# Convolution over 514 columns, a Silu gate for the last chunk, and an own order for the tail

## What was changed

The convolution's buffers grow to 514 columns. The taps write their overhang of two columns into columns 512 and 513, GpSimd copies these to hc for the next chunk and clears them (one copy and one clear per step; only the clear in the last chunk of a sequence), and the taps on VectorE wait for that clear. ScalarE's copies into halo and VectorE's four operations that made hc are gone. In the last chunk (u = NU-1) ScalarE applies Silu to the gate, VectorE has no gate operation, GpSimd multiplies Silu's result by the value, and the down projection is added with factor 1.0. The dense work after the last attention gets an order of its own, y_tail: the output projection's norms and transposes of the last chunk stand between the down projection's pieces of the chunk before it, each reload of x1 stands behind the store of the same block, and at the very end the norms of the output blocks stand between the last pieces of the down projection.

```diff
     def y_up(u):
-        st = [("hc", u, 0)] if u % NT else []
+        st = []
...
+    def y_tail():
+
+        p, d = NU - 1, NU - 2
+        st = [("dn", d, 0), ("qo", p, 0), ("dn", d, 1), ("qo", p, 1), ("on", p, 0), ("dn", d, 2), ("on", p, 1), ("otr", p, 0), ("dn", d, 3), ("qo", p, 2),
+              ("otr", p, 1), ("dn", d, 4), ("on", p, 2), ("qo", p, 3), ("dn", d, 5), ("on", p, 3), ("otr", p, 2), ("dn", d, 6), ("otr", p, 3)]
+        st += [("dn", d, i) for i in range(7, 14)]
+        st += [("qe", d, 0), ("dn", d, 14), ("en", d, 0), ("xl", p, 0), ("qe", d, 1), ("dn", d, 15), ("en", d, 1), ("xl", p, 1), ("qe", d, 2),
+               ("en", d, 2), ("xl", p, 2), ("qe", d, 3), ("en", d, 3), ("xl", p, 3)]
+        st += [("op", p, i) for i in range(5)]
+        st += [("qh", p, 0), ("op", p, 5), ("hn", p, 0), ("qh", p, 1), ("op", p, 6), ("htr", p, 0), ("hn", p, 1), ("qh", p, 2), ("op", p, 7),
+               ("htr", p, 1), ("hn", p, 2), ("qh", p, 3), ("htr", p, 2), ("hn", p, 3), ("htr", p, 3)]
+        last = [("dn", p, i) for i in range(13)]
+        for i in range(4):
+            last += [("qe", p, i), ("en", p, i)] + ([("dn", p, 13 + i)] if i < 3 else [])
+        return st + y_up(p) + last
...
-    ORDER += y_dense(NU) + y_up(NU - 1) + y_dense(NU + 1)
+    ORDER += y_tail()
...
-        cg = [arena.take([128, 512], F32) for _ in range(2)]
-        cv = [arena.take([128, 512], F32) for _ in range(2)]
+        cgv = [arena.take([128, 2, 514], F32) for _ in range(2)]
+        cg, cv = ([t_[:, half, :] for t_ in cgv] for half in range(2))
...
# ScalarE
-                    act.activation(out=dst, in_=p[:], func=AF.Identity, scale=cw[:, cj, 2:3], bias=cw[:, cj, 3:4]).then_inc(d_lin)
-                    if T < NT - 1:
-                        if i == 0 and half == 0 and T:
-                            act.wait_ge(d_hc, b * (NT - 1) + T)
-                        act.activation(out=halo[:, cj, :], in_=p[:, 510:512], func=AF.Copy).then_inc(d_hal)
+                    act.activation(out=dst[:, 0:512], in_=p[:], func=AF.Identity, scale=cw[:, cj, 2:3], bias=cw[:, cj, 3:4]).then_inc(d_lin)
...
-                    act.activation(out=th[i % 2], in_=cg[i % 2], func=AF.Tanh, scale=0.5).then_inc(d_th)
+                    if u == NU - 1:
+                        act.activation(out=th[i % 2], in_=cg[i % 2][:, 0:512], func=AF.Silu).then_inc(d_th)
+                    else:
+                        act.activation(out=th[i % 2], in_=cg[i % 2][:, 0:512], func=AF.Tanh, scale=0.5).then_inc(d_th)
...
# VectorE
-                elif kind == "hc":
-                    dve.wait_ge(d_hal, (b * (NT - 1) + T) * NJ * 2)
-                    own.settle(mul(hc[:, :, 0], halo[:, :, 1], cw[:, :, 1]))
-                    own.settle(mul(hc[:, :, 1], halo[:, :, 0], cw[:, :, 0]))
-                    own.settle(mul(hc[:, :, 0], hc[:, :, 0], hc[:, :, 1], ALU.add))
-                    mul(hc[:, :, 1], halo[:, :, 1], cw[:, :, 0]).then_inc(d_hc)
-                    dve.wait_ge(d_hc, b * (NT - 1) + T)
...
                     dve.wait_ge(d_lin, lin_c.at[(u, i, half)])
-                    if T < NT - 1:
-                        dve.wait_ge(d_hal, hal_c.at[(u, i, half)])
-                    own.settle(dve.scalar_tensor_tensor(out=dst[:, 1:512], in0=p[:, 0:511], scalar=w1, in1=dst[:, 1:512], op0=ALU.mult, op1=ALU.add))
-                    ins = dve.scalar_tensor_tensor(out=dst[:, 2:512], in0=p[:, 0:510], scalar=w0, in1=dst[:, 2:512], op0=ALU.mult, op1=ALU.add)
+                    dve.wait_ge(d_hz, u * NJ + i + 1)
+                    own.settle(dve.scalar_tensor_tensor(out=dst[:, 1:513], in0=p[:], scalar=w1, in1=dst[:, 1:513], op0=ALU.mult, op1=ALU.add))
+                    ins = dve.scalar_tensor_tensor(out=dst[:, 2:514], in0=p[:], scalar=w0, in1=dst[:, 2:514], op0=ALU.mult, op1=ALU.add)
                     ins.then_inc(freed(key))
                     if T:
                         is_taken(dve, key)
+                        if half == 0:
+                            dve.wait_ge(d_hc, (b * (NT - 1) + T - 1) * NJ + i + 1)
                         mul(dst[:, 0:2], dst[:, 0:2], hc[:, cj, :], ALU.add).then_inc(done)
-                elif kind == "gt":
+                elif kind == "gt" and u < NU - 1:
...
# GpSimd
-                    pool.wait_ge(d_sg, n + 1)
+                    s = i % 2
+                    gate = cg[s][:, 0:512] if u < NU - 1 else th[s]
+                    if u < NU - 1:
+                        pool.wait_ge(d_sg, n + 1)
+                    else:
+                        pool.wait_ge(d_th, n + 1)
                     wait_conv(pool, u, i, 1)
-                    pool.tensor_tensor(out=gT[:, i, :], in0=cg[i % 2], in1=cv[i % 2], op=ALU.mult).then_inc(d_gt)
+                    pool.tensor_tensor(out=gT[:, i, :], in0=gate, in1=cv[s][:, 0:512], op=ALU.mult).then_inc(d_gt)
+                    if T < NT - 1:
+                        pool.tensor_copy(hc[:, 2 * i:2 * i + 2, :], cgv[s][:, :, 512:514]).then_inc(d_hc)
+                        pool.wait_ge(d_hc, (b * (NT - 1) + T) * NJ + i + 1)
+                    pool.memset(cgv[s][:, :, 512:514], 0.0).then_inc(d_hz)
```

More of the change, by code:

```diff
@@ L244, in build_program @@
     bk = Banks()
-    xseq, sp_c, lks_c, lkz_c, kcp_c, xn_c, gt_c, lin_c, hal_c, ms_c, msv_c, rs_c = (Tally() for _ in range(12))
+    xseq, sp_c, lks_c, lkz_c, kcp_c, xn_c, gt_c, lin_c, ms_c, msv_c, rs_c = (Tally() for _ in range(11))
     xn_slot, xn_before = {}, {}
@@ L365, in build_program @@
             lin_c.add((u, i, 0 if kind == "cg" else 1))
-            if T < NT - 1:
-                hal_c.add((u, i, 0 if kind == "cg" else 1))
         elif kind == "gt":
@@ L447, in build_program @@
         gT = gT_flat.rearrange("p (a b) -> p a b", a=NJ)
-        cg = [arena.take([128, 512], F32) for _ in range(2)]
-        cv = [arena.take([128, 512], F32) for _ in range(2)]
+        cgv = [arena.take([128, 2, 514], F32) for _ in range(2)]
+        cg, cv = ([t_[:, half, :] for t_ in cgv] for half in range(2))
         th = [arena.take([128, 512], F32) for _ in range(2)]
         junk = th[1].bitcast(BF16)
-        halo = arena.take([128, 2 * NJ, 2], F32)
         hc = arena.take([128, 2 * NJ, 2], F32)
@@ L486, in build_program @@
         d_y = sem("d_y")
-        d_lin, d_cg, d_cv, d_th, d_sg, d_gt, d_hc, d_hal = (
-            sem(n) for n in ("d_lin", "d_cg", "d_cv", "d_th", "d_sg", "d_gt", "d_hc", "d_hal"))
+        d_lin, d_cg, d_cv, d_th, d_sg, d_gt, d_hc, d_hz = (
+            sem(n) for n in ("d_lin", "d_cg", "d_cv", "d_th", "d_sg", "d_gt", "d_hc", "d_hz"))
         a_end = []
@@ L961, in scalar_program @@
                         act.wait_ge(d_gt, u * NJ + i - 1)
-                    act.activation(out=dst, in_=p[:], func=AF.Identity, scale=cw[:, cj, 2:3], bias=cw[:, cj, 3:4]).then_inc(d_lin)
-                    if T < NT - 1:
-                        if i == 0 and half == 0 and T:
-                            act.wait_ge(d_hc, b * (NT - 1) + T)
-                        act.activation(out=halo[:, cj, :], in_=p[:, 510:512], func=AF.Copy).then_inc(d_hal)
+                    act.activation(out=dst[:, 0:512], in_=p[:], func=AF.Identity, scale=cw[:, cj, 2:3], bias=cw[:, cj, 3:4]).then_inc(d_lin)
                 elif kind == "gt":
                     wait_conv(act, u, i, 0)
-                    if u * NJ + i >= 2:
+                    if u == NU - 1 and i >= 2:
+                        act.wait_ge(d_gt, u * NJ + i - 1)
+                    elif u * NJ + i >= 2:
                         act.wait_ge(d_sg, u * NJ + i - 1)
@@ L972, in scalar_program @@
                         act.wait_ge(d_ms, squares)
-                    act.activation(out=th[i % 2], in_=cg[i % 2], func=AF.Tanh, scale=0.5).then_inc(d_th)
+                    if u == NU - 1:
+                        act.activation(out=th[i % 2], in_=cg[i % 2][:, 0:512], func=AF.Silu).then_inc(d_th)
+                    else:
+                        act.activation(out=th[i % 2], in_=cg[i % 2][:, 0:512], func=AF.Tanh, scale=0.5).then_inc(d_th)
                 elif kind == "qe":
                     c = 64 + ((u * 4 + i) % 4) * 4
-                    act.wait_ge(d_sg, (u + 1) * NJ)
+                    act.wait_ge(d_gt, (u + 1) * NJ)
                     is_taken(act, (u, "dn", 12 + i))
@@ L1217, in vector_program @@
                         is_taken(dve, key)
+                        if half == 0:
+                            dve.wait_ge(d_hc, (b * (NT - 1) + T - 1) * NJ + i + 1)
                         mul(dst[:, 0:2], dst[:, 0:2], hc[:, cj, :], ALU.add).then_inc(done)
-                elif kind == "gt":
+                elif kind == "gt" and u < NU - 1:
                     dve.wait_ge(d_th, u * NJ + i + 1)
                     s = i % 2
-                    dve.scalar_tensor_tensor(out=cg[s], in0=th[s], scalar=1.0, in1=cg[s], op0=ALU.add, op1=ALU.mult).then_inc(d_sg)
```

(5 more changed lines are left out.)

## The computation

```python
D_MODEL, BATCH, SEQ, D_FF, CONV_WIDTH = 1024, 16, 2048, 2816, 3

def causal_depthwise_conv(h, w, b):          # y[t] = w0*h[t-2] + w1*h[t-1] + w2*h[t] + b, per channel
    y = lax.conv_general_dilated(h, w[:, None, :], window_strides=(1,),
        padding=[(CONV_WIDTH - 1, 0)], dimension_numbers=('NWC', 'WIO', 'NWC'),
        feature_group_count=h.shape[-1])
    return y + b

p = rmsnorm(x, g_mix) @ w_in                              # q, k, v of both attentions
o = concat([rmsnorm(o_sb, g_sb_out), rmsnorm(o_mla, g_mla_out)])   # stick-breaking, latent
x = x + o @ w_out
u = rmsnorm(x, g_ffn) @ w_up                              # (B, S, 2 * D_FF)
u = causal_depthwise_conv(u, conv_w, conv_b)
gate, val = u[..., :D_FF], u[..., D_FF:]
x = x + (jax.nn.silu(gate) * val) @ w_down
return rmsnorm(x, g_final)
```

## Baseline

| what | value |
|---|---|
| median of 3 runs | 2848.22 us (2844.91 to 2864.11) |
| profiled execution, its time | 2835.45 us |
| span of its slowest core | 2833.9 us (cores 2805.8 to 2833.9) |
| busy share PE, ACT, DVE, POOL | 81%, 65%, 54%, 11% |
| last chunk's convolution, first matmul to first matmul of the down projection | 2671.76 to 2785.86 us |
| stretch 2150 to 2200 us (convolution beside attention): PE busy | 49.62 of 50 us |
| stretch 1500 to 1550 us (convolution beside the shortest attention): PE, DVE, ACT busy | 41.66, 40.83, 24.64 us |
| idle time of ACT before its linear part (L962), ended by the product on POOL | 223.8 us of the span |
| output store, issue to landing | 3.0 us (median, 512 KB) |
| load of x, issue to landing | 6.0 us (median, 512 KB) |
| four output stores of the chunk before last, first issued | 2628.58 us |
| first square for the last chunk's second norm | 2654.57 us |
| last DVE normalisation before the last output store, begins / the span ends | 2829.5 / 2833.9 us |

### Its profile

How to read it: one execution, slowest core, us unless ns; L and a number is a source line. 1 busy time by engine, 2 the same in 40 slices (tenths; PEclk the granted TensorE clock), 3 DMA queues, 4 the chain that set the end, 5 groups by cost and what they waited for, 6 DMA issues and landing times.

```text
span 2833.9 us, 64382 instructions; the slowest of 8 cores (2805.8 to 2833.9 us)
## 1 busy us (share of the span) xinstructions
PE 2284.2 (81%) x17568; PEld 1396.4 (49%) x17568; DVE 1519.6 (54%) x3230; ACT 1851.1 (65%) x4368; POOL 306.3 (11%) x355
## 2 busy tenths in 40 slices
PE   4475678868799888898888787989889887898786
PEld 3243344346454565544653464546554454556435
DVE  4323335653567645576448634675557534574573
ACT  2356665566777888786645667677767888783432
POOL 1000002210002100021002100120002100021020
PEclk9697798989999999999999999999999998999898
DMA  7522237947434323342544343444434232243442
GB/s 164 169 65 88 64 92 163 205 114 175 140 116 146 116 89 114 104 133 91 173 142 125 99 136 122 145 136 127 131 109 135 75 111 100 79 128 108 148 128 88
DMA packets 120692, 346.71 MB, mean 122 GB/s; under 512 B 11936, under 2 KB 44448, under 8 KB 120352
## 3 DMA queue, kind: packets, MB, share of 16 engines
q1 hardware_dynamic: 114016, 317.55, 35.3%
q0 software_dynamic: 6336, 25.04, 5.5%
HBM read 306.82 MB, written 60.75 MB: 130 GB/s over the span
## 4 chain that ended last, share of the span: by engine, by line
PE 54%; DVE 12%; issue 11%; ACT 10%; DMA 9%; POOL 2%; ACTq 1%; DVEq 1%; SPq 1%; POOLq 0%
PE pb L778 12%; PE pb L788 11%; PE pb L767 4%; PE pb L723 4%; PE pb L663 3%; PE pb L616 3%; DVE arena L1213 3%; PE pb L631 3%; DVE arena L1214 2%; PE pb L634 2%; POOL arena L1283 2%; PE pb L683 2%; DVE arena L996 2%; DMA b_up<-arena 2%; ACT arena L856 2%
## 5 line engine op out<-in xcount | busy, mean ns | idle before, releaser
L778 PE MATMUL pb<-arena 128*128 128x512 bf16 x2816 | 672.8, 383 | 39.3 <-DVE arena L1214 36.3
L962 ACT ACTIVATE arena<-pb,arena 128x512 f32<-128x512 f32 x352 | 275.6, 783 | 234.9 <-POOL arena L1283 223.8
L778 PEld LDWEIGHTS pb<-arena 128*128 128x128 bf16 x2816 | 258.8, 98 | 342.5 <-issue 81.7
L996 DVE TENSOR_TENSOR arena<-arena 128x512 bf16<-128x512 bf16 (+8 forms) x1298 | 340.6, 281 | 155.0 <-PE pb L634 49.5
L846 ACT ACTIVATE arena<-pb 128x512 bf16<-128x512 f32 (+3 forms) x640 | 346.2, 541 | 88.0 <-PE pb L647 82.4
L837 ACT ACTIVATE arena<-pb 128x512 f32<-128x512 f32 (+3 forms) x640 | 344.6, 538 | 80.3 <-PE pb L619 49.1
L865 ACT ACTIVATE arena<-pb 128x512 bf16<-128x512 f32 (+3 forms) x640 | 315.6, 547 | 117.0 <-PE pb L666 58.1
L856 ACT ACTIVATE arena<-arena 128x512 bf16<-128x512 f32 (+3 forms) x640 | 369.0, 577 | 23.7 <-DVE arena L996 20.7
L788 PE MATMUL pb<-arena 128*128 128x256 bf16 x2816 | 342.0, 282 | 48.6 <-POOL arena L1283 28.7
L1283 POOL TENSOR_TENSOR arena<-arena 128x512 bf16<-128x512 f32 x176 | 223.6, 1270 | 1449.4 <-DVE arena L1222 1449.2
L1213 DVE SCALAR_TENSOR_TENSOR arena<-pb,arena 128x511 f32<-128x511 f32 x352 | 263.0, 747 | 185.3 <-ACT arena L966 156.1
(11 more groups left out here) (97 smaller groups left out, 2785.2 us busy)
## 6 DMA issues: line engine op xcount, KB each, us to landing
arena<-b_up SPq DMA_DIRECT2D x154, 512.0 KB, 4.0
arena<-b_dn SPq DMA_DIRECT2D x56, 704.0 KB, 5.1
arena<-x SPq DMA_DIRECT2D x60, 512.0 KB, 6.0
arena<-b_in SPq DMA_DIRECT2D x42, 512.0 KB, 4.9
out<-arena SPq DMA_DIRECT2D x32, 512.0 KB, 3.0
arena<-b_out SPq DMA_DIRECT2D x28, 512.0 KB, 4.8
arena<-w_up POOLq DMA_DIRECT2D x22, 512.0 KB, 8.2
b_up<-arena SPq DMA_DIRECT2D x22, 512.0 KB, 9.6
```

The lines of the kernel that those rows point to most:

```text
L778: ins = pe.matmul(p[:], lhsT=wu[:, kc, part * 128:(part + 1) * 128], rhs=hF[:, kc, :], start=(kc == 0), stop=(kc == 7))
L996: return dve.tensor_tensor(out=out, in0=a, in1=b_, op=op)
```

## Expected

The prediction took the last chunk's convolution to be bound by a closed ring of 4.96 us a step, and PE to be nearly full beside attention. Gains 27 + 2 + 1.5 + 5, some 35 us, gave 2813 us, range 2798 to 2830.

## Measured

Run time went down by 0.69%.

The changed kernel takes 2831.52 us against 2851.45 us for the kernel before in the runs made side by side; the ratio is 0.9931 with a 95% interval of 0.9914 to 0.9947. That is a gain of 19.7 us where 35 were forecast, and the time lies 1.5 us above the upper end of the range, 2830 us. The forecast counted from 2848.22 us; in this pair the kernel before took 3.2 us more than that.

The account below looks back on a forecast made before the run.

Parts of the forecast that it names:

- four terms: Whole kernel: gains of 27 us (last convolution), 2 (norms and transposes under the down projection), 1.5 (end), 5 (beside attention).
- the ring of linear part, taps, gate operation and product: Last chunk's convolution: closed dependency loop, 4.96 us per step, 22 steps taking 114.1 us up to the down projection.
- The last convolution: Last chunk: Silu takes the gate operation off DVE, steps fall to about 3.64 us, stage to 86 to 87; 27 us gained.
- The tail's reloads: Before the last convolution: norms and transposes move under the down projection, but reloads and stores wait in turn; 2 us gained.
- a round: SP queue at the tail: a reload waits for its block's store, the next store behind it; four of 3.0 us and issue.
- The end: End of the kernel, new order of the tail: 1.5 us gained.
- Beside attention: Six chunks beside attention: halo copies go, 181 ns each, two a step, mostly hidden because PE is busy; 5 us gained.
- The way to a slower kernel: Beside attention: small POOL operations delay taps 0.5 us in each of 154 steps, costing 77 us; 2890 us; slower: chance 0.03.
- the tail's gain: After the last attention: the forecast saving from the last convolution and the tail order, 30.5 us.

## Review

### Why the prediction was wrong, point by point

The forecast was 35 us, 1.2%, from four terms; the measured gain is 19.7 us (0.9931, interval 0.9914 to 0.9947). The direction was right, and so was the place of the gain: the main cause is the Silu gate of the last chunk, which opens the ring of linear part, taps, gate operation and product. With that edit alone the last convolution fell from 114.2 to 87.1 us. What kept the whole change from more is its new order at the tail, which lost 9.3 us (putting the old order back took the two stretches around the convolution from 87.9 and 11.7 us to 83.1 and 7.2), and added waits on VectorE.

- **The last convolution: 27 us forecast, 22.0 measured.** The step was to take 3.64 us, bound by VectorE, and with Silu alone it takes 3.63. In the changed kernel it takes 3.84 us. The step that failed here is VectorE's time per step: the diff shows a cost that the sum left out, three new waits a step on the engine that binds, one for the clear in each half and one for hc. The forecast looked at the copy and the clear on GpSimd and not at the waits for them. The waits were long satisfied (a clear that a tap waits for had ended 2.6 us before the tap began), and still the operation behind them starts 0.07 to 0.08 us later. With the wait for the clear dropped for the value half and the one for hc made once per chunk, the step took 3.70 us and the stage 89.3 instead of 92.2. Over 22 steps the 0.21 us between 3.84 and 3.63 make 4.6 of the 5.0 us that were missed. The Trainium skill, Perfetto Trace Analysis, section "Identifying Dependency Chains", says that an instruction waiting on several engines may have further wait instructions put ahead of it. The changed kernel's trace agrees: the wait for the clear is an EVENT_SEMAPHORE of its own, of 21 ns, ahead of each half's first tap (31 of them between 2700.5 and 2758.9 us), and from the two-column add's start to the next tap's it is 0.18 us with it and 0.10 without.
- **The tail's reloads: 2 us gained forecast, 4.9 lost.** The forecast saw that each store would wait behind a reload that waits for the store before, and priced a round at 3.0 us, the median landing time of the whole span. The rounds took 2.68, 7.36, 5.30 and 4.89 us, 20.2 us in all. The step that failed is this term's size: the median over all the stores of the span stood for four stores that run beside reloads and weight loads. The trace of the kernel before had a nearer row: there these same four stores, sent within 5.1 us, took 7.6 us to land in the median. With the reloads behind all four stores, and nothing else changed, the stretch fell from 87.9 to 77.8 us, so the item's place cost 10.1 us and the rest of the reordering was worth 5.2.
- **The end: 1.5 us gained forecast, 4.5 lost.** The forecast put 1.5 us there without working it out. The step that failed is the order on VectorE, where an add now stands behind each norm: VectorE works in its order, so the add of the last piece of block i+1 waited for the norm of block i, and the square of block i+1 for that add, a ring of 3.62 us per block after PE had nothing left to do. With the old end alone put back, the time from the last matmul to the end went from 11.7 to 7.2 us, the 7.2 of the kernel before.
- **Beside attention: 5 us forecast, of that size but not shown.** With the 514 columns alone the kernel took 0.9976 of the time before (interval 0.9944 to 1.0009), 7 us with an uncertainty of 9. The traces point the same way: from the second chunk's down projection to the seventh's, two kernels with 512 columns took 1644.0 and 1646.4 us, and five with 514 columns and all the waits 1632.8 to 1640.6, all five shorter, by some 7 us from middle to middle. That TensorE is near full there and most of the freed ScalarE time stays hidden holds: over 20 us is excluded. The way to a slower kernel, copy and clear on GpSimd holding back the taps by 0.5 us, did not come: the copy takes 185 ns and the clear 102. Its time was given as 2890 us; with the tail's gain alone taken off, 2848 + 77 - 30.5, it would be 2895.

The terms together: 5 us less from the convolution, 6.9 from the reloads, 6 from the end are 17.9 off the 35 and leave 17.1, against 19.7 measured. A kernel with both orders mended and the waits thinned took 0.9822 of the time before (interval 0.9770 to 0.9873), a gain of at least 36 us, so the 35 us that were forecast were there to be had. Its stages at the tail account for 29.9 us of that: 24.9 in the convolution, 5.0 ahead of it, none at the end. Where the rest comes from was not resolved.

### What to carry to other kernels

Before an item that waits for a transfer is moved on an in-order issuing engine, look at what stands behind it there, and price the chain by what such transfers take at that place of the trace, not by the median of the span. When an epilogue is interleaved with the last matmuls, look whether a step of their evacuation comes to stand behind a step of the epilogue on the same engine, as it did here for 4.5 us; with the evacuations finished earlier in the order that loss was gone. On the engine that binds, count waits as work: some 0.07 us each here even when long satisfied, so let one wait cover both halves, or a whole chunk.

### What the runs showed of the hardware that was not expected

- An added, already satisfied wait on VectorE moved the next operation by 0.07 to 0.08 us: a convolution step bound by VectorE took 3.63 us without the three waits, 3.84 with them, and 3.70 with one left.
- GpSimd's product of the same shape took 1270 ns with cg and cv as buffers of 512 columns and 1091 ns with both halves in one buffer of 514 columns each, in every kernel of either kind, whether its first operand was cg or th. What in the placement does it was not tried.
- Four stores of 512 KB, sent one at a time, took between 2.68 and 7.36 us to land, where the median of the span was 3.4, and 7.6 us in the median when the kernel before sent them within 5.1 us; the slowest of the four shared the time with a reload and two weight loads of the same core.
